# Token block 1 of the first norm moved ahead of the third weight piece, in a two-layer trunk on one core

### What is the reference?

```
def rmsnorm(x, g):
    xf = x.astype(jnp.float32)
    y = xf * lax.rsqrt(jnp.mean(xf * xf, axis=-1, keepdims=True) + EPS)
    return (y * g.astype(jnp.float32)).astype(x.dtype)

def token_mixer(hn, w_in, ...):
    p = hn @ w_in
    xc, gb_c, gc_c, q, k, v, g_out, a_low, gate_a, gate_b = jnp.split(p, idx, axis=-1)
    ...

for l in range(DEPTH):
    x = x + token_mixer(rmsnorm(x, ln1_g[l]), ...)
    h = rmsnorm(x, ln2_g[l])
    x = x + (swiglu(h, ...) if l % 2 == 0 else moe(h, ...))
return rmsnorm(x, final_g)
```

### Which lines change?

In layer 0 ScalarE squares token block 1 right behind the second `xt_hi`, ahead of piece 2; VectorE takes its mean and scales it ahead of `w_lo` of piece 2; TensorE transposes token block 1 behind two value passes in place of three; and two zero matmuls stand in place of six ahead of the first transposes.

```
@@ ScalarE
                     norm_transposed(0, (1,))
-                    until(3)
                     norm_squares(0, (2, 3))
                     until(4)
@@ TensorE
             ins.then_inc(gain_spread, 1)
-            keep_warm(6, bank[3])
+            keep_warm(2, bank[3])
             pe.wait_ge(base_in, 16)
...
                 value_pass(base, 0, 0, 0, 8 * l)
                 value_pass(base, 0, 1, 0, 8 * l)
-                if l == 0:
-                    value_pass(base + 2, 1, 0, 0, 8 * l)
                 transposes(2 * l, 1, 0)
                 transposes(2 * l, 1, 1)
-                if l:
-                    value_pass(base + 2, 1, 0, 0, 8 * l)
+                value_pass(base + 2, 1, 0, 0, 8 * l)
                 value_pass(base + 2, 1, 1, 0, 8 * l)
                 low_rank(claim(l, "alow"), l)
```

### What does the profiler show before the change?

One profiled execution on the slowest core, in us unless ns is written; L12 is line 12 of the kernel. 1 busy time (PEld: TensorE's weight loads), 2 busy tenths in 40 slices (PEclk: granted clock), 3 DMA queues, 4 the chain that ended last, 5 costly groups with the idle time before them and its releaser, 6 DMA issues.

```text
span 1448.6 us, 36068 instructions
## 1 busy us (share of the span) xinstructions
PE 1425.9 (98%) x16611; PEld 900.2 (62%) x16611; DVE 471.3 (33%) x800; ACT 323.8 (22%) x443; POOL 131.5 (9%) x160
## 2 busy tenths in 40 slices
PE   8999999999999999999999999999999999999996
PEld 7999999999999974354354354344344345345344
DVE  5775765555667563111111111111111111111102
ACT  5554454444646431000000000000000000000001
POOL 2650000000363000000000000000000000000000
PEclk9999999999999999999999999999999999999998
DMA  9755556566465545999999999999999999999992
GB/s 318 248 175 176 175 175 200 190 210 198 145 208 190 196 172 220 418 419 404 406 420 388 408 421 389 398 421 399 405 419 385 408 421 400 389 422 404 398 417 92
DMA packets 132509, 457.90 MB, mean 316 GB/s; under 512 B 8003, under 2 KB 71649, under 8 KB 118034
## 3 DMA queue, kind: packets, MB, share of 16 engines
q1 hardware_dynamic: 130498, 449.94, 80.7%
q0 software_dynamic: 1872, 5.80, 1.2%
HBM read 453.60 MB, written 2.10 MB: 315 GB/s over the span
## 4 chain that ended last, share of the span: by engine, by line
PE 95%; DVE 2%; DMA 1%; issue 1%; ACT 0%; POOL 0%; SPq 0%; POOLq 0%; DVEq 0%
PE bank L1338 94%; DMA mem<-in_w_in_dram 1%; PE bank L1491 1%; DVE w_lo L714 0%; PE bank L1368 0%; DVE mem L762 0%; DVE mem L756 0%; ACT mem L529 0%; DVE mem L982 0%; DVE mem L945 0%; DVE x L778 0%; PE bank L1585 0%; PE bank L1459 0%; POOL ors L1306 0%; PE bank L1522 0%
## 5 line engine op out<-in xcount | busy, mean ns | idle before, releaser
L1338 PE MATMUL bank<-mem 128*32 128x448 f32 (+2 forms) x11632 | 877.5, 463 | 0.8 <-DVE mem L1181 0.6
L1338 PEld LDWEIGHTS bank<-mem 128*32 128x32 f32 (+1 forms) x11632 | 380.3, 110 | 492.5 <-issue 373.9
L714 DVE TENSOR_TENSOR w_lo<-mem,w_hi 128x1024 fp32r<-128x1024 f32 x178 | 223.3, 1271 | 128.4 <-ACT w_hi L506 127.5
L1338 PE MATMUL bank<-xt_hi,w_hi 128*128 128x256 f32 x864 | 238.8, 276 | 0.0
L1338 PE MATMUL bank<-xt_hi,w_lo 128*128 128x256 f32 x864 | 237.6, 275 | 0.0
L1338 PE MATMUL bank<-xt_lo,w_hi 128*128 128x256 f32 x864 | 237.6, 275 | 0.0
L506 ACT CAST w_hi<-mem 128x1024 fp32r<-128x1024 f32 x178 | 184.3, 1048 | 173.7 <-PE bank L1338 168.0
L1207 DVE TENSOR_TENSOR mem<-mem,bank 128x448 f32<-128x448 f32 x48 | 26.9, 616 | 452.2 <-PE bank L1338 452.2
L1338 PEld LDWEIGHTS bank<-xt_hi,w_hi 128*128 128x128 f32 x864 | 165.8, 192 | 1.3 <-issue 0.7
L1338 PEld LDWEIGHTS bank<-xt_lo,w_hi 128*128 128x128 f32 x864 | 165.8, 192 | 0.3
L1338 PEld LDWEIGHTS bank<-xt_hi,w_lo 128*128 128x128 f32 x864 | 165.9, 192 | 0.0
(11 more groups left out here) (194 smaller groups left out, 867.6 us busy)
## 6 DMA issues: line engine op xcount, KB each, us to landing
mem<-in_eg_dram SPq DMA_DIRECT2D x128, 896.0 KB, 8.2
mem<-in_eu_dram SPq DMA_DIRECT2D x128, 896.0 KB, 7.6
mem<-in_ed_dram SPq DMA_DIRECT2D x112, 1024.0 KB, 10.5
mem<-in_w_in_dram SPq DMA_DIRECT2D x40, 1024.0 KB, 5.6
mem<-in_fg_dram SPq DMA_DIRECT2D x11, 1024.0 KB, 5.3
mem<-in_fu_dram SPq DMA_DIRECT2D x11, 1024.0 KB, 5.3
mem<-in_fd_dram SPq DMA_DIRECT2D x11, 1024.0 KB, 4.8
mem<-in_w_br_dram SPq DMA_DIRECT2D x8, 1024.0 KB, 5.1
```

The lines of the kernel that those rows point to most:

```text
L714: nc.vector.tensor_tensor(w_lo[:, q % H, :], src, w_hi[:, q % H, :].bitcast(F32), ALU.subtract).then_inc(lo_done, 1)
L1338: return nc.tensor.matmul(out, lhs, rhs, start=first, stop=last, skip_group_check=True)
```

### How long did it take before?

| | |
|---|---|
| median of three | 1450.92 us |
| profiled execution: its own time | 1450.44 us |
| profiled execution: its span | 1448.6 us |
| busy PE / DVE / ACT / POOL | 1425.9 / 471.3 / 323.8 / 131.5 us |
| share of PE in the chain that ended last | 95% |
| load of x, token block 1: issued, and its time to landing | 2.48 us, 7.9 us |
| six zero matmuls in front | start 6.32 us, 2.93 us together |
| TensorE idle from 22 to 100 us | 0 |

### Did it help?

Change in run time: -0.15%.

The changed kernel took 1447.74 us as the median of 20 executions (1446.61 to 1449.78), the kernel before 1450.77 us as the median of 20 beside it (1449.02 to 1451.4). The ratio is 0.9985, with an interval of 0.9979 to 0.9991; that is 2.2 us, between 1.3 and 3.0. The medians stand 3.0 us apart because the times of before fall in two groups, nine up to 1449.98 and eleven from 1450.68, and its median lies in the upper one.

What follows compares the result with a forecast made beforehand. The prediction took waits for weight pieces and token block 1's serial norm steps, not TensorE, as the bound. Low-rank products at 20.2 instead of 21.77 us give 1.5 us, hence 1449.4 us, range 1447.9 to 1451.3.

Steps and rivals of the forecast that it cites:

- TensorE is not the bound: Layer 0's first stage: TensorE waits 1.34 us for piece 2's low part; token block 1's norm steps come only behind that.
- the prediction's sum: First stage of layer 0: low-rank products start at 20.2 us instead of 21.77, a gain of 1.5 us.
- two squares in ScalarE's idle time: ScalarE ahead of piece 2: token block 1's two squares, 0.62 us each, fit from 12.2 to 13.4 us.
- scaling ahead of two splits of 1.2 us each: VectorE: scaling ends at 16.1 us instead of 18.96; pieces 2 and 3, 1.22 each, end at 18.4.
- transposes between the second and the third pass: TensorE: two passes to 15.4 us, transposes to 16.9, piece 2 from 17.2, piece 3 to 20.0.
- the lead reaches the end: Rest of the stage: TensorE has no idle time from 22 us, so an earlier start should reach the end.
- The zero matmuls: Ahead of TensorE's first pass: taking out four gives nothing, since that pass waited for xt_lo.
- The way in which it could have been slower: TensorE's first 24 matmuls at half rate, 0.22 us each: adds 2.6 us, about 1452.5 us; slower by over 0.2%: 0.07.

Runs made afterwards that it cites:

- after with the fill: The changed kernel with five more zero matmuls in TensorE's waits around the router; median 1447.84 us, mean 1447.61 of 11 executions.

### Why was the prediction right, and what it did not see?

**The main cause: token block 1's norm no longer waits for the third weight piece.** The prediction said that at this place TensorE is not the bound: the third weight piece is split first, and only then are the squares, scaling and split of token block 1 done. That is so. A mark for it is the start of four products with `w_a2`, which follow the low-rank products; from 22 to 100 us TensorE has no idle time. In the profile of before they begin 11.98 us after the cast of the third piece does; with the new order they begin 10.40 us after it. With four zero matmuls fewer in front, and with five more around the router, the old order showed 11.98 again; two further profiles of the new order showed 10.38 and 10.33, and the new order with the six zero matmuls of before took 1447.7 us as its median (ratio 0.9987, 0.9978 to 0.9996). The gain is 1.58 us between the two profiles, where the prediction's sum had 1.5. The old chain hangs on the second chunk of weights (which brings the third piece), the new one on the first, so the gain varies with the time between the two landings: by the eight profiles it is 1.5 to 1.9 us.

**The steps of that sum.** It put the start of the low-rank products at 20.2 us instead of 21.77. The profile had 21.14, but its first weight chunk had landed 1.02 us later than in the profile of before (10.14 against 9.12). From that landing on, the chain that ended last passes it on in full; with the 1.02 us taken off the start is 20.12. So the terms (two squares in ScalarE's idle time, scaling ahead of two splits of 1.2 us each, transposes between the second and the third pass) held. That the new chain would hang on the first chunk, and so lose the gain in sight when this lands late, the prediction did not say.

**That the lead reaches the end.** It does: in every profile the expert stretch lasts 873.1 us, and from the `w_a2` products to its start there are 533.6 or 535.2 us whatever the front did. The second number is the clock, below.

**TensorE's order is part of it.** With only ScalarE and VectorE reordered the kernel took 1450.5 us (ratio 1.0004, 0.9995 to 1.0013), no gain: the scaled rows were ready at 15.87 us and their transposes ran at 18.57, behind a pass that waited for a weight piece. The Trainium skill, "PSUM — Partial Sum Buffer", section "Engine vs sequencer instructions", says that matmuls start and complete in program order; this trace agrees, with 2.7 us between ready and run. TensorE's new order with the old one of ScalarE and VectorE was not run.

**The zero matmuls: right as a rule, wrong for early weights.** The prediction gave nothing for the four that were taken out. Alone they moved nothing (ratio 1.0001, 0.9992 to 1.001), in a kernel whose profile had the first chunk cast from 9.38 us on. But where the cast began at 8.39 us, the transposes behind six zero matmuls held the first `xt_hi` back to 10.13 us; with two, and the cast from 8.31, it ran at 9.26. For such executions they are worth up to 0.8 us at that step; what that gives at the end was not measured apart.

**The way in which it could have been slower exists, but costs less.** The prediction feared that with fewer zero matmuls the first two passes run at half rate, and put 2.6 us on it. (Its time for that, 1452.5 us, does not follow from its own terms: 1449.4 + 2.6 is 1452.0.) In the new kernel with extra zero matmuls at the router (its front is that of the change) this happened: starts 0.21 us apart instead of 0.11. The two passes took 4.8 us up to the transposes where they take 3.4 at the full rate, so the delay there was 1.4 us and not 2.6. Of this, 0.35 us arrived at the `w_a2` products (15.87 us behind the cast of the first piece, against 15.52), because the third pass also needs the low part of the third piece: that was ready at 16.8 us, and the pass began at 17.27. So this term was mis-sized twice, in the delay itself and in the assumption that a delay of TensorE ahead of the transposes is paid in full.

**What the prediction did not see: a clock far behind the change.** It gave 1449.4 us, a gain of 1.5; the ratio of 0.9985 is 2.2 us (1.3 to 3.0), the medians lie 3.0 apart, and the new median of 1447.74 is 0.16 us under the range. Part of the distance in time is its starting point: 1450.92 us, the median of three, while the mean of 74 executions of the old kernel is 1450.0, from which a gain of 1.5 gives 1448.5. The times of the old kernel fall in two groups. In four of the eight profiles, with either order, the granted clock fell to 0.50 at the gather of token rows behind the router; the gather then took 4.48 us instead of 2.80 (3.84 in the profile where the clock fell 1.2 us ahead of it and slowed the matmuls there as well), and the way to the expert stretch 1.6 us more. Five zero matmuls more in TensorE's waits around the router left the gather at 2.80 us in both profiles and none of 11 executions of the old kernel above 1449.72 us, where 27 of 74 without them lie above 1450.6. So the clock is the difference between the profiles, and with good support between the groups.

**What stays open.** The 2.2 us are more than 1.58, but their interval holds both. The new kernel had 4 of 31 executions above 1449.0 us. If these counts were the executions with the half clock, its being rarer would be worth (27/74 - 4/31) x 1.65 = 0.4 us, an estimate, and 2.0 of the 2.2 would be explained. But times do not tell the clock surely, since the landing of the chunks spreads them too: the profiled execution of the old kernel had the half clock at 1450.44 us, and the new kernel with the extra zero matmuls had one at 1449.07. So it is not shown that the half clock is rarer after the change, nor why it should be.

### What carries over to other kernels?

In a pipeline of a norm and of weight pieces that the same engines split, put the norm's steps for the next block into the time in which the engine waits for a weight to land, and move the consumer of the result on TensorE as well; the reorder of the two other engines without TensorE's gave nothing here. When two profiles are compared over a microsecond or two, align them first on the landing of the load that the chain hangs on: 0.63 us of visible lead was a gain of 1.58. And look at single times, not only medians: with two groups 1.6 us apart, the medians here stood 3.0 us apart for a change worth about 1.6.

### What did the runs show of the hardware?

- The first weight chunk's cast began between 8.31 and 10.14 us in eight profiles with the same loads in front. The new order passes that on: the `w_a2` products begin 15.52 to 15.54 us behind it in three profiles whose landings lie 1.8 us apart.
- TensorE's granted clock fell to 0.50 between 548.0 and 549.7 us in four of eight profiles and rose again 3 to 4 us later, while TensorE was busy with the gather; ahead of it lay matmuls with 8 columns and waits of 0.35 to 0.56 us. The same matmuls and waits stand ahead of the gather in the two profiles of after, where the clock stayed at 1.00, so they are not enough by themselves. With the waits filled it stayed at 1.00 in both profiles.
- In the first 16 us the windows show a clock of 1.00 throughout, also where the matmuls' starts are 0.21 us apart instead of 0.11. There the spacing tells the rate and the clock column doesn't: the trace of after with the fill has no clock record before 15.99 us, that of after none before 11.37, and the view prints 1.00 where there is none. Just at 15.85 to 16.03 us the starts go from 0.21 to 0.11 us apart. With the same front, two executions ran their first passes at 0.11 and one at 0.21. The Trainium skill, "TensorE: Matmul & The Clock Gate", section "What's actually happening", says that how many matmuls at a kernel's start run at the low clock varies from run to run of one kernel; the three executions agree.
